# Two query heads per transpose, half of the queries turned in the last dense group and half in the attention steps, and the stage meeting before attention left out

## The edit

Two neighbouring heads are turned by one transpose straight from `f1`, without copies. One head's columns then stand in partitions 0 to 63 and the other's in 64 to 127; ScalarE writes the high part in the same half and VectorE the low part in the other half. Units 0 to 3 (heads 0 to 7) are turned inside dense chunks 13 and 14, units 4 to 7 (heads 8 to 15) in attention steps 1 to 4. The scores, maxima and exponentials of step 0 are in the last dense chunk, whose second half follows the scores. The meeting is left out, and semaphores of single results stand in its place. The second rotation, the gates and the preparation of the compressed values move into the steps (`late_dve`); the compressed scores move from steps 1 to 8 to steps 5 to 12. Placements in SBUF change with them.

```diff
@@ -2394,21 +2402,59 @@
         def dup_k(n):
             return dq[:, 2 + n // 2, 4 * (n % 2):4 * (n % 2) + 4]
 
-        def dup_q(e, hf, i):
-            src = f1[:, i, hf * 512:hf * 512 + 512].rearrange("p (h d) -> p h d", d=HD).unsqueeze(2).to_broadcast([P, QH // 2, 2, HD])
-            return e.tensor_copy(dq[:, i], src) if hf == 0 else e.activation(dq[:, i], src, ACT.Copy)
-
+        CB = 3
         K_BANK = (5, 6, 7, 5)
-        Q_BANK = lambda t: 2 + t % 6
+
+        def q_bank(u):
+            return 1 + u % 2 if u < NT else CB
+
+        def q_heads(h):
+            return (qTa if h < QH // 2 else qTb)[:, h % (QH // 2)]
+
+        def turn_q(pe, u):
+            pe.wait_ge(sem("rotated"), 3 + u // NT)
+            if u == NT:
+                pe.wait_ge(sem("hc_done"), 2)
+            elif u >= 2:
+                pe.wait_ge(sem("q_lo"), 4 + u - (1 if u < NT else 0))
+            for q in range(4):
+                at = (QH // 2 * (u // NT) + 2 * q) * HD
+                ins = pe.transpose(bank[q_bank(u)][:, q * P:(q + 1) * P], f1[:, u % NT, at:at + 2 * HD], ident)
+            ins.then_inc(sem("q_turned"), 1)
+
+        def q_parts(u, r):
+            heads = (qTa if u < NT else qTb)[:, r::2, (u % NT) * P:(u % NT + 1) * P]
+            rows = slice(64 * r, 64 * r + 64)
+            return heads, b4(q_bank(u)), rows, slice(64 - 64 * r, 128 - 64 * r)
+
+        def query_hi(a, u):
+            a.e.wait_ge(sem("q_turned"), 4 + u + 1)
+            for r in range(2):
+                heads, src, rows, _ = q_parts(u, r)
+                ins = a.e.activation(heads[rows], src[rows], ACT.Copy, scale=HD ** -0.5)
+            a.sig(ins, sem("q_hi"), 4 + u + 1)
+
+        def query_lo(v, u):
+            v.e.wait_ge(sem("q_hi"), 4 + u + 1)
+            for r in range(2):
+                heads, src, rows, other = q_parts(u, r)
+                ins = v.e.scalar_tensor_tensor(heads[other], src[rows], HD ** -0.5, heads[rows].bitcast(F32), ALU.mult, ALU.subtract)
+            v.sig(ins, sem("q_lo"), 4 + u + 1)
+
+        def rotated(v, tmp, off, nh, n):
+            x = f1[:, :, off:off + nh * HD].rearrange("p i (h d) -> p i h d", d=HD)
+            sn, cs = (csn[:, 0:NT, m, :].unsqueeze(2).to_broadcast([P, NT, nh, HALF]) for m in range(2))
+            t = [tmp[:, m, :, 0:nh * HALF].rearrange("p i (h d) -> p i h d", d=HALF) for m in range(4)]
+            v.sig(rotary(v, x[:, :, :, 0:HALF], x[:, :, :, HALF:2 * HALF], sn, cs, t), sem("rotated"), n)
 
...
@@ -2493,32 +2531,33 @@
                     turn_k(2)
                 if d == 10:
                     turn_k(3)
-            for d in range(12, 16):
-                dense(d, (1, 2, 3, 0) if d == 12 else range(NT))
-                if d == 12:
-                    in_f1(2)
-                compress(d - 8)
-                if d == 13:
-                    for m in range(2):
-                        ins = pe.matmul(bank[1][0:64, 0:64], hcT[:, m, :], PR("w2k")[:, m * 64:(m + 1) * 64], start=(m == 0), stop=(m == 1))
-                    ins.then_inc(sem("cmp_turned"), 1)
-                if d == 14:
-                    pe.wait_ge(sem("cmp_copied"), 1)
-                    pe.transpose(bank[1][:, 0:64], kcp[:, :, :].rearrange("p a d -> p (a d)"), ident[0:64, 0:64]).then_inc(sem("cmp_turned"), 1)
-            for t in range(16):
-                turn_q(t)
-                if t == 2:
-                    pe.wait_ge(sem("w_lo"), C_IN1 + 16)
-                    pe.wait_ge(sem("w_used"), RING + C_OUT1)
-                    pe.sem_inc(sem("w_hi"), C_OUT1 - C_CMP)
-                    pe.sem_inc(sem("w_lo"), C_OUT1 - C_CMP)
-                if t == 10:
-                    pe.wait_ge(sem("cmp_copied"), 3)
-                    for gr in range(KG):
-                        for m in range(2):
-                            ins = pe.matmul(bank[1][:, gr * 64:(gr + 1) * 64], hrep[:, m, gr].rearrange("p j n -> p (j n)"), PR("w2v")[:, m * 64:(m + 1) * 64],
-                                            start=(m == 0), stop=(m == 1))
-                    ins.then_inc(sem("cmp_turned"), 1)
+            every = range(NT)
+            dense(12, (1, 2, 3, 0))
+            in_f1(2)
+            for m in range(2):
+                ins = pe.matmul(bank[0][0:64, 0:64], hcT[:, m, :], PR("w2k")[:, m * 64:(m + 1) * 64], start=(m == 0), stop=(m == 1))
+            ins.then_inc(sem("cmp_turned"), 1)
+            compress(4)
+            dense(13, every, (0,))
+            turn_q(pe, 0)
+            turn_q(pe, 1)
+            dense(13, every, (1,))
+            compress(5)
+            dense(14, every, (0,))
+            pe.wait_ge(sem("cmp_copied"), 1)
+            pe.transpose(bank[0][:, 0:64], kcp[:, :, :].rearrange("p a d -> p (a d)"), ident[0:64, 0:64]).then_inc(sem("cmp_turned"), 1)
+            turn_q(pe, 2)
+            turn_q(pe, 3)
+            dense(14, every, (1,))
+            compress(6)
+            dense(15, every, (0,))
+            compress(7)
+            pe.wait_ge(sem("q_lo"), 4 + NT)
+            pe.wait_ge(sem("cmp_copied"), 2)
+            for i in range(NT):
+                score_hi(pe, 0, i)
+                score_lo(pe, 0, i)
+            dense(15, every, (1,))
 
...
@@ -2693,63 +2713,91 @@
             key(3)
             split1_lo(v, 13)
             f1_out(v, 2, False)
+            turned_by(e, 2)
+            rotated(v, rot, 0, QH // 2, 3)
             split1_lo(v, 14)
-            split1_lo(v, 15)
-            turned_by(2)
-            rotated(0, QH // 2, 3)
-            e.wait_ge(sem("gates"), 1)
-            for b in range(2):
-                src = f1[:, :, GT + QH * (1 + b):GT + QH * (2 + b)].rearrange("p i h -> p h i")
-                v.link(e.tensor_copy(gat[:, :, b, :], src))
             e.wait_ge(sem("cmp_turned"), 1)
-            v.link(e.tensor_copy(kcs[:, :], bank[1][0:64, 0:64]))
+            v.link(e.tensor_copy(kcs[:, :], bank[0][0:64, 0:64]))
             t = [rot[0:64, m, 0, 0:HALF] for m in range(4)]
             v.link(rotary(v, kcs[:, 0:HALF], kcs[:, HALF:2 * HALF], csn[0:64, NT, 0, :], csn[0:64, NT, 1, :], t))
             v.sig(e.tensor_copy(kcp[:, :, :], kcs[:, :].unsqueeze(1).to_broadcast([2 * NCMP, 2, HD])), sem("cmp_copied"), 1)
-            e.wait_ge(sem("q_hi"), 5)
-            v.sig(e.tensor_tensor(kcT[:, 1, :], bank[1][:, 0:64], kcT[:, 0, :].bitcast(F32), ALU.subtract), sem("cmp_copied"), 2)
+            query_lo(v, 0)
+            query_lo(v, 1)
+            split1_lo(v, 15)
+            e.wait_ge(sem("cmp_turned"), 2)
+            v.link(e.tensor_copy(kcT[:, 0, :], bank[0][:, 0:64]))
+            v.sig(e.tensor_tensor(kcT[:, 1, :], bank[0][:, 0:64], kcT[:, 0, :].bitcast(F32), ALU.subtract), sem("cmp_copied"), 2)
+            query_lo(v, 2)
+            query_lo(v, 3)
+            e.wait_ge(sem("zeroed"), 2)
+            for i in range(NT):
+                peak(v, 0, i)
             f1_out(v, 3, False)
-            turned_by(3)
-            rotated(QW // 2, QH // 2, 4)
-            for n in range(16):
-                query(n)
-                if n == 5:
-                    e.wait_ge(sem("hc_done"), 2)
-                    for m in range(2):
-                        for gr in range(KG):
-                            src = hcT[:, 2 + m, gr * NCMP:(gr + 1) * NCMP].unsqueeze(1).to_broadcast([P, 4, NCMP])
-                            ins = e.tensor_copy(hrep[:, m, gr], src)
-                            v.link(ins) if m == 0 or gr == 0 else v.sig(ins, sem("cmp_copied"), 3)
-            e.wait_ge(sem("cmp_turned"), 3)
-            v.link(e.tensor_copy(vcr[:, :, :], bank[1][:, 0:128].rearrange("p (g d) -> p g d", g=2)))
-            for j in range(4):
-                v.link(e.tensor_scalar(vcb[:, :, j, :], vcr[:, :, :], C("hsel")[:, j:j + 1], None, ALU.mult))
+
+        def late_dve(v, g):
+            e = v.e
+            if g == 0:
+                turned_by(e, 3)
+                rotated(v, rotb, QW // 2, QH // 2, 4)
+            if g == 1:
+                e.wait_ge(sem("gates"), 1)
+                for b in range(2):
+                    src = f1[:, :, GT + QH * (1 + b):GT + QH * (2 + b)].rearrange("p i h -> p h i")
+                    v.link(e.tensor_copy(gat[:, :, b, :], src))
+            if 1 <= g <= NT:
+                query_lo(v, NT + g - 1)
+            if g == 11:
+                e.wait_ge(sem("hc_done"), 2)
+                for m in range(2):
+                    for gr in range(KG):
+                        src = hcT[:, 2 + m, gr * NCMP:(gr + 1) * NCMP].unsqueeze(1).to_broadcast([P, 4, NCMP])
+                        ins = e.tensor_copy(hrep[:, m, gr], src)
+                        v.link(ins) if m == 0 or gr == 0 else v.sig(ins, sem("cmp_copied"), 3)
+            if g == 14:
+                e.wait_ge(sem("cmp_turned"), 3)
+                v.sig(e.tensor_copy(vcr[:, :, :], bank[CB][:, 0:128].rearrange("p (g d) -> p g d", g=2)), sem("cmp_copied"), 4)
+            if g == 16:
+                for j in range(4):
```

(216 more changed lines are left out.)

22 lines of the change are left out of this document (2 added, 20 removed).

## The computation

```python
f = u @ nsa_w_in                       # queries, six key/value parts, gates
q, (k_c, v_c, k_s, v_s, k_w, v_w), gates = split(f)
q = partial_rotary(q, pos) * D ** -0.5  # the first 16 of 64 columns are rotated
k_s, k_w = partial_rotary(k_s, pos), partial_rotary(k_w, pos)
kc = partial_rotary(compress_blocks(k_c, pe_k, w1_k, w2_k), ...)
vc = compress_blocks(v_c, pe_v, w1_v, w2_v)   # silu(blocks @ w1) @ w2
o_c = masked_softmax(q @ kc.T) @ vc           # compressed branch
o_s = masked_softmax(q @ ksel.T) @ vsel       # 16 blocks wanted of 8: all of them
o_w = masked_softmax(q @ kw.T) @ vw           # window of 512: all of them
o = g0 * o_c + g1 * o_s + g2 * o_w
h = x + rmsnorm(o @ nsa_w_out)
```

## Where the time went without the edit

| What | Value |
|---|---|
| Time, median of 3 runs | 1495.68 us (1493.23 to 1497.63) |
| The profiled execution, its own time | 1493.72 us |
| Its span in the trace | 1491.8 us |
| PE busy | 1413.9 us, 95% of the span |
| DVE busy, ACT busy | 1080.3 us, 785.4 us |
| Chain that ended last, by engine | PE 82%, DVE 10%, ACT 5% |
| DVE, 870 to 936 us: gates, repeated hidden values, compressed values (`gat`, `hrep`, `vcr`, `vcb`) | 1.2 + 0.9 + 0.3 + 1.1 us |
| Query operations, 870 to 936 us: ACT high parts, ACT copies, DVE low parts | 9.6, 4.2, 11.1 us |

### Its profile

The page is one execution under the profiler, slowest core; times in us unless marked ns, Lnnn a source line. Parts: engine busy times, 40 slices in busy tenths (PEclk is TensorE's granted clock), DMA queues, the critical chain, the costliest instruction groups (busy, mean ns, idle before and its releaser), DMA issues.

```text
span 1491.8 us, 24333 instructions
## 1 busy us (share of the span) xinstructions
PE 1413.9 (95%) x9585; PEld 1182.9 (79%) x9585; DVE 1080.3 (72%) x1743; ACT 785.4 (53%) x1362; POOL 342.0 (23%) x277
## 2 busy tenths in 40 slices
PE   5999998999999899999999999899999899999998
PEld 4777777888778788888887887888778788888886
DVE  4378657776776778988867736677648679888876
ACT  4554435444644655555445534688745555544543
POOL 0110023322302224444302001211102144444400
PEclk9999999999999999999999999999999999999999
DMA  6222200000153222233313232000123213333311
GB/s 235 85 85 85 85 14 2 2 1 6 54 198 142 99 83 65 94 113 113 113 57 113 72 113 99 2 2 16 45 86 116 75 61 102 113 114 113 113 58 57
DMA packets 33187, 119.39 MB, mean 80 GB/s; under 512 B 3761, under 2 KB 3889, under 8 KB 33073
## 3 DMA queue, kind: packets, MB, share of 16 engines
q1 hardware_dynamic: 30960, 110.94, 21.1%
q10 hardware_dynamic: 2112, 6.89, 1.3%
HBM read 115.71 MB, written 2.10 MB: 79 GB/s over the span
## 4 chain that ended last, share of the span: by engine, by line
PE 82%; DVE 10%; ACT 5%; issue 2%; DMA 1%; DVEq 0%; ACTq 0%; POOL 0%; POOLq 0%
PE bank L380 21%; PE bank L381 20%; PE bank L382 20%; PE bank L2884 2%; PE bank L2899 2%; PE bank L1200 2%; PE bank L2874 1%; PE bank L2868 1%; PE bank L1182 1%; DVE ffo L494 1%; PE bank L2466 1%; PE bank L1146 1%; PE bank L2431 1%; PE bank L1086 1%; PE bank L1190 1%
## 5 line engine op out<-in xcount | busy, mean ns | idle before, releaser
L2282 POOL TENSOR_TENSOR R<-R 128x1024 f32<-128x1024 f32 x56 | 166.2, 2967 | 293.3 <-DMA R<-in_wstream_dram 291.1
L380 PE MATMUL bank<-uh_m,wh_m 128*128 128x512 f32 (+2 forms) x576 | 214.2, 372 | 2.1 <-DVE ul_m L501 2.1
L381 PE MATMUL bank<-ul_m,wh_m 128*128 128x512 f32 (+2 forms) x576 | 214.1, 372 | 0.0
L382 PE MATMUL bank<-uh_m,wl_m 128*128 128x512 f32 (+2 forms) x576 | 214.0, 371 | 0.0
L2127 DVE TENSOR_TENSOR wl_m<-R,wh_m 128x1024 fp32r<-128x1024 f32 x104 | 136.4, 1315 | 58.0 <-ACT wh_m L2004 58.0
L380 PE MATMUL bank<-wh_m,A_hi 128*128 128x512 f32 x392 | 154.7, 395 | 8.3 <-DVE wl_m L2127 5.3
L381 PE MATMUL bank<-wl_m,A_hi 128*128 128x512 f32 x392 | 152.7, 389 | 0.0
L382 PE MATMUL bank<-wh_m,A_lo 128*128 128x512 f32 x392 | 152.7, 389 | 0.0
L380 PEld LDWEIGHTS bank<-uh_m,wh_m 128*128 128x128 f32 x576 | 108.9, 189 | 20.5 <-DVE ul_m L501 3.0
L2004 ACT ACTIVATE wh_m<-R 128x1024 fp32r<-128x1024 f32 x104 | 108.9, 1049 | 29.8 <-PE bank L382 26.9
L2158 DVE TENSOR_TENSOR ffo<-bank,ffo 128x512 f32<-128x512 f32 x180 | 115.4, 682 | 11.2 <-PE bank L382 9.8
(11 more groups left out here) (451 smaller groups left out, 3221.8 us busy)
## 6 DMA issues: line engine op xcount, KB each, us to landing
ring<-in_wstream_dram SPq DMA_DIRECT2D x136, 512.0 KB, 3.7
R<-in_wstream_dram SPq DMA_DIRECT2D x64, 512.0 KB, 4.9
rowbuf<-in_rows_dram ACTq DMA_DIRECT2D x6, 512.0 KB, 3.6
xres<-in_x_dram SPq DMA_DIRECT2D x4, 512.0 KB, 6.9
xres<-in_x_dram ACTq DMA_DIRECT2D x1, 2048.0 KB, 10.8
out_dram<-xres SPq DMA_DIRECT2D x8, 256.0 KB, 2.0
prerow<-in_rows_dram ACTq DMA_DIRECT2D x3, 512.0 KB, 4.9
con<-in_consts_dram SPq DMA_DIRECT2D x1, 873.5 KB, 13.2
```

Of the source, the lines that this page charges most:

```text
L380: pe.matmul(out, lh, rh, start=start, stop=False, skip_group_check=onto)
L381: pe.matmul(out, lh, rl, start=False, stop=False, skip_group_check=onto)
L382: return pe.matmul(out, ll, rh, start=False, stop=stop, skip_group_check=onto)
L2282: g.sig(e.tensor_tensor(R[:, dst, :], R[:, x, :], R[:, y, :], ALU.subtract), sem("t_sum"), 28 * c + 4 * it + k)
```

## Measured

Faster: a run takes 0.52% less time than it did.

| | before | after |
|---|---|---|
| Time, median | 1494.48 us (7 runs, 1493.23 to 1497.63) | 1486.84 us (7 runs, 1483.36 to 1491.71) |
| The profiled execution, its own time | 1493.72 us | 1486.31 us |
| Its span | 1491.8 us | 1484.3 us |

The ratio after to before is 0.9948, with a 95% interval from 0.9935 to 0.9960: faster by 0.5%, 7.6 us by the medians. The forecast was 15 us and 1480.7.

The account below looks back on a forecast made before the run. TensorE was taken to set the pace in the dense projection and mostly in attention, but not between. Step 1 18 us earlier, less 3 us lost in the steps, gives 15: 1495.7 less 15 is 1480.7 us, range 1474 to 1488.

Parts of the forecast that it names:

- the work between the dense group and attention leaves the path: Between last dense work and step 1, 26.8 us: little stays on the path, so step 1 starts 18 us earlier.
- most of VectorE's added work in the steps fits in slack and only 3 us are lost there: Attention steps: VectorE gets rotation 2.6, query differences 3.4, copies about 3.5 us; mostly in slack, 3 us lost.
- the sentence on the other side: Strongest way to end slower: in-order VectorE and ScalarE queues stretch some fifteen steps by over 1.5 us, about 1500; chance 0.04.
- TensorE's own products: Attention steps: TensorE's work changes little, shorter query turns in steps 1 to 4 against one added product group in step 13.
- the query difference: VectorE in the attention steps: eight differences of the same column count as the 0.43 us rotation operations, estimated at 3.4 us.
- the tail: The stretch behind attention, to the kernel's end: the forecast gave it no term.

## Looking back

### Why the prediction was right in its direction and twice too large in its gain

**The time came out within the range, at its slow end.** 1486.84 us was measured, 1480.7 forecast, with 1474 to 1488 as the range. The gain is 7.6 us by the medians instead of 15.

**Right: the work between the dense group and attention leaves the path.** This is the main cause of the gain. The forecast had step 1 start 18 us earlier; counted from a compression chunk that lies ahead of the change, the values of step 1 start 41.86 us later instead of 61.83, that is 20.0 us earlier. The causes were weighed one by one: with the meeting put back, those values come 1.8 us later, and with the first scores put behind the last dense chunk 1.4 us. Neither is the bulk. The bulk stands in the chain of the kernel before, between its last dense work (916.9 us) and its first scores (935.60 us), a stretch that the kernel after does not have (start us, us, piece; L2579 high parts, L2399 copies, L2431 single-head transposes, L2657 a difference, L2519, L2724 and L2726 the compressed values):

```profile
917.45 0.61 ACT qT L2579
...
920.91 1.07 ACT dq L2399
...
925.45 1.12 PE bank L2431 x4
926.57 1.60 PE bank L2519 x8
928.17 4.22 PE bank L2431 x20
...
933.17 0.70 DVE qT L2657
933.90 0.30 DVE vcr L2724
...
935.19 0.30 DVE vcb L2726
```

Of these 18.7 us, summed over all pieces of the chain, 14.6 are query work and 3.4 the preparation of the compressed values. Now half of the query work runs under dense products and half in the steps, by half as many transposes and without copies; the compressed values are prepared in later steps. From there to the values of step 1 it took 11.4 us before; after, it takes 6.9 us from the end of the dense work, so that another 4.5 us are gone, the meeting among them. The dense group got 3.2 us longer (1.9 of query turns, 1.3 of scores): 18.7 and 4.5 less 3.2 are the 20.0. TensorE's granted clock was 0.66 on the mean of 925 to 945 us before and 1.00 in the kernel after from 915 to 928. What the slower clock cost was not isolated; an estimate from the chain is 2.6 us on the query turns (the last 24 took 5.34 us, and at the 0.46 us of the first four, before the clock fell, they would take 2.8).

**Wrong: that most of VectorE's added work in the steps fits in slack and only 3 us are lost there.** This is the step that failed. 12.8 us of the 20.0 were given back before the end of attention, and that is why the gain is half of the forecast. The work was summed as load on VectorE, and the order of the queues was left to the sentence on the other side: query splits ahead of the next step's maxima stretch some fifteen steps by over 1.5 us each, and the kernel gets slower, with a chance of 0.04. That mechanism did come, in four steps and at 1.46 us each. Three things came instead of the 3 us:

- *Steps 2 to 5: 5.85 us.* They took 6.08 us each instead of 4.62, while no engine was busier than 77%. ScalarE makes the query high part behind its last exponential, VectorE's difference waits for it, the next step's maxima wait behind the difference in VectorE's queue, and the last exponential waits for them: a loop of 6.2 us in which TensorE has no part. Moving the differences behind one maximum left 5.9 us, as three maxima were still behind them; moving the turns and high parts to the middle of the step, with no work added or taken away, made it 5.1 us and brought 3.3 of the 5.85 us back; a loop of 5.1 us was left in its trace, through three of the maxima. That run measured 1480.2 us, 1.1% below the kernel before, close to what had been forecast for the change as it was. The Trainium skill says under "PSUM — Partial Sum Buffer", section "Engine vs sequencer instructions", that the queues of ScalarE and VectorE are strictly first in, first out. The trace agrees: VectorE idled 9.0 us in all ahead of the four pairs of differences of steps 1 to 4, ahead of the first of them until 930.0 us, though the scores for the next step's first maximum, which stood behind it in the queue, were done by 929.03 us.
- *Steps 9 to 13: 3.0 us.* The compressed scores moved from steps 1 to 8 to steps 5 to 12, into steps that were free of them. With the softmax maximum left out, which takes two of its VectorE operations from these steps, 1.1 us came back. The rest is TensorE's own products, which the forecast had changing little: the steps then took 4.7 us each with TensorE busy 19.16 of 19.2 us, close to the 4.62 of steps 2 to 8 before, which had held these products. Taking them out of steps 1 to 4 could have paid for that there; the loop left no room for it.
- *Steps 14 to 17: 3.6 us.* All of it lies in steps 16 (7.83 us instead of 4.90) and 17 (4.90 instead of 4.24). From 990 to 1000 us VectorE was busy 9.36 of 10 us, with the compressed values' copies and the reductions now in the same steps. In the profiled run TensorE then waited and its clock fell, 1.6 us of the 3.6; in the profiled runs of five of six variants, three of them with all of this work, it did not fall there, so that this part does not belong to every execution of the change. Leaving out the maximum, at the same clock, gave 0.8 us. The other 1.3 us, in step 16, were not isolated.

**Mis-sized: the query difference.** It was taken at 0.43 us, the price of a rotation piece, "of the same column count". It covers 512 columns on half of the partitions, and took 0.69 us; eight are 5.5 us and not 3.4. That is 2.1 us more of VectorE work, not the loss. The Trainium skill, "VectorE: DVE Perf Modes", section "The TRN2 errata", has the cost grow with the free size and names no partition count; by its figures 512 elements out of PSUM would be (120 + 512) / 0.96 GHz = 658 ns, an estimate, beside the 689 ns measured.

**Right: the tail.** The forecast had no term behind attention, and the stretch from the last values to the end took 410.5 us in both traces.

### What to carry to other kernels

Before work goes into the "slack" of a pipelined step, write down the order of every queue and follow one item around: if it goes from one engine to a second and the second's next-step work stands behind it, the round trip is a lower bound of the step, however idle the engines are. Here round trips of 6.2, 5.94 and 5.06 us in three arrangements went with steps of 6.15, 5.94 and 5.07 us. Place the producer early in the step, so that the consumer never waits at the head of its queue; here that alone, without one instruction more or less, shortened the stretch to the last values by 5.1 us in its trace; 3.6 of them lie in the steps up to 13, and the rest in steps where only the run compared with it lost its full clock. And compare variants by a stretch that starts ahead of the change: run times of one kernel scattered by 2 to 8 us, while three kernels with the same work up to step 1 reached its values after 41.86, 41.85 and 41.86 us. Such a stretch is one execution, and a fall of the clock inside it alone moved it by some 1.5 us.

### What the runs showed of the hardware that was not expected

An operation on 64 partitions takes as long as one on 128 with the same columns: ScalarE's high part took 0.585 us on 64x512 and 0.598 us on 128x512, and VectorE's difference 0.689 us on 64x512, beside 0.691 us for its copy out of an accumulator (another operation) on 128x512. So two heads per transpose halve TensorE's turns, but not ScalarE's and VectorE's time for each unit of 512 columns: there are two operations per unit instead of one, and half as many units.

TensorE's granted clock can fall inside a busy stage after short waits. In the kernel after, two of TensorE's lines by time (start us, us, line, operation, idle before and what ended it) stand ahead of the stretch with a clock of 0.52, which is near the lower of its two levels (1.2 of 2.4 GHz):

```profile
1000.04 0.30 PE L2937 MATMUL bank<-con,pb 128*128 128x128 f32 x1 [0.62 <-ACT pT L3000]
...
1002.72 0.30 PE L2937 MATMUL bank<-con,pb 128*128 128x128 f32 x1 [1.69 <-ACT pT L3000]
```

Values of 40 products that take 1.32 us in other steps took 1.98 us there, and steps 14 to 17 took 20.43 us in this run and 20.32 with the meeting put back (where the clock also fell), against 18.87 us with the query turns in the middle of the step, at a clock of 1.00. So the fall cost 1.5 to 1.6 us there. It came in some of the profiled executions and not in others with the same work in these steps; with the first scores behind the dense group it came at another place (a mean of 0.72 from 956 to 962 us), and step 6 took 6.1 us instead of 4.9.
